# Decode rows: differential value product with the cached values as the held operand

### What does this kernel compute?

```python
# qd (B,T,2 kv heads,2 groups,2 maps,64); kd (B,K,2,2,64); vd (B,K,2,128)
s = einsum('bqngmd,bknmd->bngmqk', qd, kd) * 64**-0.5 - slopes * dist
p = masked_softmax(s)
a = p[:, :, :, 0] - lam * p[:, :, :, 1]
o_b = einsum('bngqk,bknv->bqngv', a, vd)      # 1024 cached rows and the new one
o_b = rms(o_b, subln) * (1 - lam_init)
```

### What does the change do?

For each decode row x and kv head nn, the 128 x 128 block of cached values is held and the four probability columns of that row and head move. Nine matmuls (eight key tiles and the new row) add up in a 128 x 4 block of PSUM; steps 19 and 20 take one row each. The result stands value by probability column. It is copied to SBUF (`turned`, step 0 of the next pair), turned back by one TensorE transpose (`turn_values`, step 1 of the next pair, behind the key transposes; for the last pair after all 96 half steps), and `outputs` takes it with one operation in place of four. `outputs` now waits for the transpose.

```diff
-                        for t in range(4 * (part - 2), 4 * (part - 1)):
-                            pe.matmul(odf[0:R, :], sco[:, S_DIF + t * R:S_DIF + (t + 1) * R], vin[:, :, t, :], start=(t == 0), stop=False)
+                        x = part - 2
+                        for nn in range(2):
+                            o = x * 8 + nn * 4
+                            for t in range(NPAGE):
+                                pe.matmul(odf[:, o:o + 4], vin[:, x, t, nn * P:(nn + 1) * P], sco[:, S_DIF + t * R + o:S_DIF + t * R + o + 4],
+                                          start=(t == 0), stop=False)
+                            at = S_DIF + NPAGE * R + o
+                            v = 256 + x * 256 + nn * P
+                            mm = pe.matmul(odf[:, o:o + 4], vnew[:, v:v + P], sco[0:1, at:at + 4], start=False, stop=True)
                         if part == 3:
-                            pe.matmul(odf[0:R, :], new(S_DIF + NPAGE * R), vnew[:, 256:768], start=False, stop=True).then_inc(pv, 1)
+                            mm.then_inc(pv, 1)
+
+                def turn_values(p):
+                    pe.wait_ge(odT_sb, p + 1)
+                    pe.transpose(odf[0:R, P:2 * P], odT[:], g.ident[:]).then_inc(odT_ps, 1)
...
                         transposed(p, h - 1)
+                    if h == 1 and p:
+                        turn_values(p - 1)
...
                             decode(p, h)
+                turn_values(NP - 1)
...
+                def turned(p):
+                    dve.wait_ge(pv, 2 * p + 2)
+                    dve.tensor_copy(odT[:], odf[:, 0:R]).then_inc(odT_sb, 1)
+
                 def outputs(p):
-                    dve.wait_ge(pv, 2 * p + 2)
+                    dve.wait_ge(odT_ps, p + 1)
...
+                    dve.tensor_scalar(o16[:, 3 * HD:5 * HD], odf[0:R, P:2 * P], weight[:, 4:5], None, ALU.mult)
...
                 def decode(p, h):
+                    if h == 0 and p:
+                        turned(p - 1)
...
+                turned(NP - 1)
                 outputs(NP - 1)
```

More of the change, by code:

```diff
@@ L1743, in gates_and_decode @@
         ps = s.sb("ps", [P, 3, R])
-        weight = s.sb("weight", [R, 8])
+        weight = s.sb("weight", [R, 5])
+        odT = s.sb("odT", [P, R])
         o16 = s.sb("o16", [R, 5 * HD])
@@ L1778, in gates_and_decode @@
             s.sem(x) for x in ("nm_done", "nmT_ps", "diag_done", "mb_ps", "shifted", "exps", "sums", "pv", "o_done"))
+        odT_sb, odT_ps = s.sem("odT_sb"), s.sem("odT_ps")
         o_out, od_in = s.pool_sem("o_out"), s.sem("od_in")
@@ L2345, in outputs @@
                     dve.tensor_scalar(weight[:, 2:4], tab[:, T_S:T_FIRST], st[:, 13:14], None, ALU.mult)
[L2346 to L2355, removed]
+                    link(dve.tensor_scalar(weight[:, 4:5], st[:, 12:13], coef[:, 0:1], None, ALU.mult))
+                    dve.tensor_scalar(o16[:, 3 * HD:5 * HD], odf[0:R, P:2 * P], weight[:, 4:5], None, ALU.mult)
+                    for i in range(2):
+                        for b, wt in enumerate((weight[:, i:i + 1], weight[:, 2 + i:3 + i], tab[:, T_S + i:T_S + i + 1])):
+                            o, a = o16[:, b * HD:(b + 1) * HD], oa[0:R, b * P + i * HD:b * P + (i + 1) * HD]
+                            if i == 0:
+                                ins = dve.tensor_scalar(o, a, wt, None, ALU.mult)
+                            else:
+                                ins = dve.scalar_tensor_tensor(out=o, in0=a, scalar=wt, in1=o, op0=ALU.mult, op1=ALU.add)
                         if i == 0:
[L2357 to L2360, removed]
                             link(ins)
```

### What does the profiler show before the change?

The page is one execution under the profiler, slowest core; times in us unless marked ns, Lnnn a source line. Parts: engine busy times, 40 slices in busy tenths (PEclk is TensorE's granted clock), DMA queues, the critical chain, the costliest instruction groups (busy, mean ns, idle before and its releaser), DMA issues. The chain is left out here.

```text
span 2301.3 us, 34001 instructions
## 1 busy us (share of the span) xinstructions
PE 2081.8 (90%) x12158; PEld 1787.5 (78%) x12158; DVE 1166.7 (51%) x2320; ACT 620.0 (27%) x1181; POOL 140.8 (6%) x187
## 2 busy tenths in 40 slices
PE   6979999969996999985887969699999999999996
PEld 1339889849995989983667957499899899998994
DVE  0433333332235666664887744455645646545547
ACT  2113334411223665651773012221111111111100
POOL 0030000010300000000102000000000000000003
PEclk9989999989996999895999989899999999999997
DMA  9765445212101000000002441131110111111104
GB/s 313 253 197 174 140 144 166 71 46 69 47 2 59 1 0 0 0 0 0 1 0 92 126 167 47 57 91 28 55 55 27 55 50 32 55 31 51 36 0 157
DMA packets 132688, 166.64 MB, mean 72 GB/s; under 512 B 15891, under 2 KB 98675, under 8 KB 132548
## 3 DMA queue, kind: packets, MB, share of 16 engines
q1 hardware_dynamic: 117790, 134.75, 18.5%
q0 software_dynamic: 5008, 17.71, 2.4%
q10 hardware_dynamic: 9808, 13.11, 1.7%
HBM read 144.87 MB, written 22.77 MB: 73 GB/s over the span
## 5 line engine op out<-in xcount | busy, mean ns | idle before, releaser
L1634 DVE TENSOR_TENSOR late_x<-late_x,ffn_po 128x512 f32<-128x512 f32 (+1 forms) x396 | 257.1, 684 | 2.0
L1619 DVE TENSOR_TENSOR ffn_av<-ffn_pv,ffn_sg 128x344 f32<-128x344 f32 x66 | 34.1, 516 | 339.2 <-PE ffn_pv L1567 339.2
L1534 ACT ACTIVATE ffn_sg<-ffn_pg 128x344 f32<-128x344 f32 x66 | 30.2, 458 | 586.6 <-PE ffn_pg L1567 586.6
L1567 PE MATMUL ffn_pg<-late_words_hi,ffn_uhi 128*128 128x344 f32 x528 | 170.1, 322 | 14.9 <-DVE ffn_ulo L1601 14.9
L1567 PE MATMUL ffn_pg<-late_words_lo,ffn_uhi 128*128 128x344 f32 x528 | 169.7, 321 | 0.0
L1567 PE MATMUL ffn_pg<-late_words_hi,ffn_ulo 128*128 128x344 f32 x528 | 169.6, 321 | 0.0
L1567 PE MATMUL ffn_pv<-late_words_hi,ffn_uhi 128*128 128x344 f32 x528 | 168.6, 319 | 0.0
L1567 PE MATMUL ffn_pv<-late_words_lo,ffn_uhi 128*128 128x344 f32 x528 | 168.5, 319 | 0.0
L1567 PE MATMUL ffn_pv<-late_words_hi,ffn_ulo 128*128 128x344 f32 x528 | 168.3, 319 | 0.0
L1583 PE MATMUL ffn_po<-ffn_ohi,ffn_a_hi 128*128 128x512 f32 (+1 forms) x396 | 157.5, 398 | 7.2 <-DVE late_x L1634 7.2
L1583 PE MATMUL ffn_po<-ffn_olo,ffn_a_hi 128*128 128x512 f32 (+1 forms) x396 | 157.7, 398 | 0.0
(11 more groups left out here) (451 smaller groups left out, 4546.7 us busy)
## 6 DMA issues: line engine op xcount, KB each, us to landing
mod_wr<-in_w_ada SPq DMA_DIRECT2D x12, 2048.0 KB, 8.9
ffn_raw_u<-in_w_ffn_in SPq DMA_DIRECT2D x44, 512.0 KB, 5.7
dec_kin<-in_cache_kv SPq DMA_DIRECT2D x64, 256.0 KB, 3.5
ffn_raw_o<-in_w_ffn_out SPq DMA_DIRECT2D x22, 512.0 KB, 3.8
gate_d<-dec_gate ACTq DMA_DIRECT2D x48, 172.0 KB, 2.2
late_x<-gate_d SPq DMA_DIRECT2D x8, 1032.0 KB, 5.4
dec_raw<-in_w_in POOLq DMA_DIRECT2D x16, 512.0 KB, 5.5
dec_vin<-in_cache_kv SPq DMA_DIRECT2D x64, 128.0 KB, 2.1
```

Of the source, the lines that this page charges most:

```text
L1534: act.activation(sg[(j + c) % 2][:], pg[(j + c) % 2][:, 0:TCH], ACT.Silu).then_inc(silu_done, 1)
L1567: mm = pe.matmul(bank[b][:, 0:TCH], w[j][:, v * KD + k, :], h[:, k, tok], start=(k == 0 and q == 0), stop=(k == KD - 1 and q == 2))
L1619: dve.tensor_tensor(av[b][:], pv[b][:, 0:TCH], sg[b][:], ALU.mult).then_inc(a_done, 1)
L1634: dve.tensor_tensor(part, part, po[(j * NO + u) % 4][0:r, :], ALU.add).then_inc(o_read, 1)
```

### What were the times without the change?

| | before |
|---|---|
| time, median of 3 (lowest to highest) | 2302.58 us (2302.22 to 2305.25) |
| the profiled execution: its time / its span | 2303.02 us / 2301.3 us |
| PE busy, share of the span | 2081.8 us, 90% |
| PE weight loads | 1787.5 us, 78% |
| DVE / ACT / POOL busy | 1166.7 / 620.0 / 140.8 us |
| mean granted TensorE clock | 0.939 |
| PE busy between 210 and 480 us of the span | 268.5 of 270 us |
| PE busy between 500 and 515 us | 0 of 15 us |

### What was expected?

TensorE was taken to bound the stage until the last gate matmul, then the last pair's chain. Stage end 6.8 us plus stalls 2 minus TensorE saving 1.5 gave +7.3 us, so 2309.5 us, range 2306 to 2314 us.

### Did it help?

The edit cost 1.7% of the run time.

The changed kernel takes 2341.99 us (median of 4, 2339.37 to 2344.83) against 2303.66 us before: ratio 1.0166, 95% interval 1.0149 to 1.0184. That is 38 us slower, outside the predicted range of 2306 to 2314 us.

What follows compares the result with a forecast made beforehand.

Steps and rivals of the forecast that it cites:

- a 4-column matmul moves 128 times less hardly counts: In the new value product on TensorE: fewer moving columns hardly matter, since each matmul pays for a weight load; no size given.
- sum of +7.3 us: Whole kernel: 6.8 us at the stage's end plus 2 us of stalls minus 1.5 us saved on TensorE.
- The prediction's opposite case: Four-column records come every 0.07 us, not 0.10; TensorE saves 10 us in four pairs, 2301 us; faster by over 0.2%: 0.04.
- The product's length: Product steps on TensorE: 72 records a pair, 7.2 us, about 7.5 us with change-overs, against 8.0 us before.
- The saving of 2 us: TensorE over four pairs: shorter products save 2 us, of which four transposes with their copies give 0.5 back.
- The end of the stage: Behind the last gates: last outputs start 7.8 us later but lose 1.08 us of chained operations, costing 6.8 us.
- The waits between pairs: Outputs wait about 4 us for the transpose, delaying key copies: 0.6 us TensorE stall on each of three pairs, 2 us.

### Why was the prediction wrong?

**The main cause of the loss is TensorE's clock.** The change lets four columns move past a freshly loaded block of values, in 36 matmuls per pair of rows: 32 with a 128 x 128 block and four with the new row. Within and behind them the granted clock fell to 0.50 while TensorE was busy without a gap (12.00 of 12 us). In the stage the low clock held for 71.6 us in place of 3.4 and took the unchanged gate matmuls from 0.157 to 0.288 us apiece; by that ratio it cost some 31 us of the 43.8 us that the traced execution lost there, an estimate. 47.7 of the 71.6 us lay at the products, 23.9 us behind waits that the late turn caused. With 64 columns moving in place of four, of which four were used, the same blocks loaded in the same order and the result turned back early in both, the time fell from 2328.4 to 2306.3 us: 22.1 us for moving more columns. The low clock in the stage went from 54.5 us to none in the profiled executions (the second was the fastest of its ten), and the mean granted clock over the whole span lay at 0.927 to 0.929 in all executions with four columns and at 0.938 to 0.942 in all with 64, where it was before the change. The Trainium skill, "TensorE: Matmul & The Clock Gate", Part 1, says that the clock gate goes by how busy TensorE was recently, and that it has two levels; the trace agrees on the two levels (1.00 and 0.50). On busy time as the profile counts it the trace decides otherwise: between 258 and 270 us TensorE was busy for 12.00 of 12 us in both kernels, at 0.50 in the one and at 1.00 in the other, and what differed between the two kernels was the number of columns moved.

**The step that failed**: "a 4-column matmul moves 128 times less hardly counts, since it pays for a weight load". By this the prediction put the effect of the few moving columns at nothing. It counted the length of the new matmuls and held the clock at the 1.00 of the rows it had read; what the runs showed in its place is the low clock, some 31 us that stand in no term of its sum of +7.3 us. The form had been seen in the kernel before only in the score steps, eight records between blocks of gate matmuls, and there the clock stays at full but for 3.4 us, right behind such a step that had waited 0.78 us. The change puts 36 records between blocks of 12 gate matmuls; with 18 at a time, in twice as many places, the clock fell as well (81.8 us low). The prediction's opposite case, a faster kernel, also turned on record spacing alone and named no clock.

**The product's length was mis-sized**: 7.5 us a pair of rows was predicted from eight records in 0.95 us, at full clock a pair takes 2 x 4.27 = 8.5 us, against 8.0 before. A record comes every 0.115 us rather than every 0.10. It is 0.118 us with 64 columns moving (1.89 us for 16 records), so up to there the spacing is not that of the columns. The saving of 2 us was a loss of 2 us. The Trainium skill, "TensorE: Matmul & The Clock Gate", Part 2, has the load's time scale with the held operand's columns. The trace agrees: the held operand has 128 columns in both forms, and the spacing hardly moves (0.115 and 0.118 us) from 4 to 64 moving columns. (The prediction's sum is also 0.4 us off: 2302.6 us and 7.3 us make 2309.9 us.)

**The end of the stage was right**: the last pair's turned result is transposed behind all gate matmuls and its outputs wait for that, and 6.8 us were predicted. From the stage's last matmul to the next stage's first it took 28.9 us in place of 22.2, 6.7 us more. Issuing the last transpose one half step behind its products gave back 6.9 us (2342.0 to 2335.1 us).

**The waits between pairs were right in kind and too small**: the prediction had outputs wait for the transpose and 2 us of TensorE stall come of it. Outputs, then the compressed keys, then ScalarE's root, then its key copies moved back as predicted. TensorE waited 4.6 us more for key copies, not 2, with single waits of 1.4 to 2.4 us between the pairs. The clock fell behind most of them too, which the prediction had left out: with 64 columns moving and the turn still late, 23.8 us at low clock lay behind such waits, and the kernel took 2328.3 us; with the turn early as well it took 2306.3 us and had none. Adding only the copy, the transpose and the wait to the old kernel cost 18.6 us (2303.0 to 2321.6 us).

**The two causes together**: 64 columns alone gave back 13.7 us, the early turns alone 13.6 us, both 35.7 us of 38.3. Together they give back 8.4 us more than one by one, a rough figure, as the four executions with 64 columns alone lay between 2318.7 and 2331.4 us. The traces show part of why: with 64 columns alone 34.0 us were low, 23.8 of them behind waits, with early turns alone 54.5 us, all at the products, and with both none in the traced execution. How the two work on each other beyond that stays open.

### What carries over to other kernels?

Before turning a product round so that a long operand is held and a few columns move, price the clock as well as the spacing: many four-column matmuls close together can slow down the wide matmuls beside them, even with no idle time. Put a result that is turned back where its consumer ran before, and never behind a queue of unrelated work on the engine. When TensorE is fully busy and yet slower, compare the spacing of an unchanged neighbour (here the gate matmuls, 0.157 and 0.29 us) and the granted clock before looking for waits.

### What did the runs show of the hardware that was not expected?

- The granted clock fell to 0.50 with TensorE busy for 12.00 of 12 us, in four-column matmuls and the 344-column ones between them. With 64 columns in the same places it was 1.00.
- Placing a chain of nine four-column matmuls before each of four blocks of 12 gate matmuls, in place of two chains before each of two, didn't help (2344.6 against 2342.0 us).
- Waits of TensorE of 1.4 to 3.5 us were mostly followed by low clock: three waits of 8.5 us in all by 10.2 us of it, where the old product was kept, and three of 5.2 us by 23.8 us with 64 columns moving.
- A wait of 1.41 us behind the first pair was followed by 17.1 us of low clock in one trace and by none in another, with the same instructions up to there. One of 0.78 us was followed by 3.4 us in the kernel before, and by none with 64 columns and early turns. What decides this stays open.
